# A gated mixer and FFN block: three tiles mixed ahead of the first FFN, mixer four tiles ahead, mixed tiles through DRAM

### What does this kernel compute?

```python
mod = jax.nn.silu(c) @ w_ada + b_ada
shift1, scale1, gate1, shift2, scale2, gate2 = [m[:, None, :] for m in jnp.split(mod, 6, axis=-1)]

h = rms_norm(x, norm1_pre) * (1.0 + scale1) + shift1
z = h @ w_in                                     # 1024 -> 1536
# spatial_gating: u, v = split(gelu(z_a)); u * (w_causal @ layer_norm(v) + b_spatial), chunks of 128
y_a = spatial_gating(z[..., :1024], w_spatial, b_spatial, ln_v_gain, ln_v_bias)
# multiscale_pool: trailing-window means (2, 4, 8, 16) minus the token, a 128x128 product per group
y_b = multiscale_pool(z[..., 1024:], w_pool, b_pool, pool_scale)
mix = jnp.concatenate([y_a, y_b], axis=-1) @ w_out
x = x + gate1 * rms_norm(mix, norm1_post)

h = rms_norm(x, norm2_pre) * (1.0 + scale2) + shift2
f = jnp.square(jax.nn.relu(h @ w_fc1)) @ w_fc2   # 1024 -> 4096 -> 1024
x = x + gate2 * rms_norm(f, norm2_post)
```

### What does the change do?

- Tiles 0, 1 and 2 are mixed before the first FFN, with the stages of two tiles interleaved; tile 3's first norm and transposes too.
- In the FFN of tile 0 the mixers of tiles 3 and 4 run; from then on the mixer is four tiles ahead (tile i+4 in the FFN of tile i), and the second norm of tile i+1 stays at steps 13 to 15 of tile i. The last four FFNs have no mixer in them.
- Tiles 0 and 1 stay in SBUF. Every later tile is stored to DRAM as fp32 after its mixer (a "spill", 1 MB) and loaded again for its FFN.
- The late modulations 0 and 2 are scaled on ScalarE and summed on GpSimd; VectorE keeps number 1. All three now stand before the first FFN; before, the last was inside it.
- Slabs 0 and 1 of fc2 and chunks 2 and 3 of fc1 are asked for after the last late modulation, slabs 2 and 3 after the spill of tile 2, which lies in their buffers. Which FFN writes a slab's bf16 copy changes too (WB).

```diff
+PRE = 3
+AHEAD = 4
+WB = (3, 2, 4, 1, 3, 2, 4, 3, 3, 2, 4, 1, 3, 2, 4, 4)
+STEADY = {3: (1,), 4: (3,), 5: (4,), 6: (5,), 7: (6, 9, 7), 9: (8,), 11: (10,), 12: (11,)}
+NORM2 = {13: 13, 14: 14, 15: 15}
+FIRST = {0: ((3, 5),), 1: ((3, 6), (3, 9), (3, 7)), 3: ((3, 8),), 4: ((3, 10), (3, 11)), 8: ((4, 1),), 9: ((4, 3), (4, 4)),
+         10: ((4, 5), (1, 13)), 11: ((4, 6), (4, 9), (4, 7), (1, 14)), 12: ((1, 15),), 13: ((4, 8),), 14: ((4, 10), (4, 11))}
+def stages(i, jp, nt):
+    if i == 0:
+        return FIRST.get(jp, ())
+    mixed = tuple((i + AHEAD, m) for m in STEADY.get(jp, ())) if i + AHEAD < nt else ()
+    return mixed + (((i + 1, NORM2[jp]),) if jp in NORM2 and i + 1 < nt else ())
...
+        def xm_tile(t):
+            if t < 2:
+                return xb[:, t, :]
+            if t == 2:
+                return fc2buf[:, 2:4, :, :].rearrange("p a j n -> p (a j n)").bitcast(F32)
+            return xb[:, 2, :]
...
-        PAIR_HOME = ((4, 5, 6, 7), (0, 1, 2, 3), (8, 2, 3, 2))
+        PAIR_HOME = ((4, 5, 6, 7), (0, 1, 2, 3), (1, 2, 3, 0))
...
+        def sp_spill(e, t, s):
+            if 2 <= t < NT:
+                e.wait_ge(S["d_res"], 4 * t + 2 * s + 2)
+                at = t * T + s * 128
+                e.dma_start(out=x2s_d[at:at + 128, :], in_=xm(t, s)).then_inc(S["st_m%d" % (t % 6)], 16)
+        def sp_x2_load(e, i):
+            if 2 <= i < NT:
+                e.wait_ge(S["st_m%d" % (i % 6)], 32 * spills(i))
+                e.wait_ge(S["st_x%d" % (i % 2)], 32 * (i // 2))
+                e.dma_start(out=xb[:, i % 2, :].rearrange("p (s d) -> p s d", s=2),
+                            in_=rows2(x2s_d, i)).then_inc(S["l_x%d" % (i % 2)], 16)
...
         def pool_slab(e, G):
...
-            if G == 2:
+            if G < 2:
                 e.wait_ge(S["p_ada"], NB)
+                e.wait_ge(S["p_red"], 3)
+            elif G < 4:
+                e.wait_ge(S["st_m2"], 32)
...
         def pool_fc1(e, c):
-            if c < 3:
-                e.wait_ge(S["p_red"], 1 if c < 2 else 2)
-            else:
-                e.wait_ge(S["d_unit"], 24)
+            e.wait_ge(S["p_red"], 1 if c < 2 else 3)
+            if c == 2:
+                e.wait_ge(S["g_late"], 14)
...
+        def pool_late(e, v):
+            at = 0 if v == 0 else 7
+            for k in range(1, 8):
+                e.wait_ge(S["a_late"], (0 if v == 0 else 8) + k + 1)
+                if k > 1:
+                    e.wait_ge(S["g_late"], at + k - 1)
+                e.tensor_tensor(out=unit(v, 0), in0=unit(v, 0), in1=unit(v, k), op=ALU.add).then_inc(S["g_late"], 1)
...
         def tensor_program(e):
...
+            pe_mix(e, 0, 7)
+            pe_ada(e, 9)
+            pe_ada(e, 10)
+            pe_mix(e, 1, 4)
             e.wait_ge(S["a_wsp"], 1)
             pe_mix(e, 0, 8)
             pe_ada(e, 11)
+            pe_mix(e, 1, 5)
             e.wait_ge(S["l_wout"], 16)
             pe_mix(e, 0, 10)
             pe_mix(e, 0, 11)
+            pe_mix(e, 1, 6)
+            pe_mix(e, 2, 4)
+            pe_mix(e, 1, 7)
             pe_late(e, 0)
+            pe_late(e, 1)
+            pe_mix(e, 2, 5)
+            pe_mix(e, 1, 8)
+            pe_mix(e, 2, 6)
+            pe_mix(e, 1, 10)
+            pe_mix(e, 1, 11)
+            pe_mix(e, 2, 7)
             pe_mix(e, 0, 15)
-            pe_late(e, 1)
+            pe_late(e, 2)
+            pe_mix(e, 2, 8)
+            pe_mix(e, 3, 4)
+            pe_mix(e, 2, 10)
+            pe_mix(e, 2, 11)
             for i in range(NT):
...
-                    if n == 3:
-                        pe_late(e, 2)
-                    if n == 4:
-                        e.wait_ge(S["d_gp"], 6)
-                    if i + 1 < NT:
-                        pe_mix(e, i + 1, jp)
+                    for t, m in stages(i, jp, NT):
+                        pe_mix(e, t, m)
```

More of the change, by code:

```diff
@@ L30, with mixed_by, ffns_before, banks @@
 FB = (4, 5)
+def stages(i, jp, nt):
[3 more added lines that the diff above has]
+    return mixed + (((i + 1, NORM2[jp]),) if jp in NORM2 and i + 1 < nt else ())
+def mixed_by(i, nt):
+    return min(i + AHEAD + 1, nt)
+def ffns_before(t):
+    return max(t - AHEAD, 0)
+def banks(t, m):
+    if t == 1 or (t == 3 and m == 4):
+        return FB
+    return MB
 class Count:
@@ L202, in fc1_home, with n2_banks @@
         def fc1_home(c):
-            return (c + 2) % 4
+            return (2, 3, 1, 0)[c]
+        def n2_banks(i):
+            return (2, 3) if i == 0 else MB
         def rows2(dram, i):
@@ L312, in sync_program @@
                         sp_store(e, i - 1, jp - 3)
-                    if jp == 6 and i + 2 < NT:
-                        sp_x_load(e, i + 2)
+                    if jp == 6:
+                        sp_x2_load(e, i + 1)
+                    if i == 0:
+                        if jp == 0:
+                            sp_spill(e, 2, 0)
+                            sp_spill(e, 2, 1)
+                        if jp in (5, 6):
+                            sp_spill(e, 3, jp - 5)
+                        if jp == 7:
+                            sp_x_load(e, 4)
+                        if jp == 15:
+                            sp_spill(e, 4, 0)
+                    elif jp in (13, 14):
+                        sp_spill(e, t, jp - 13)
                 sp_slab(e, 16 * i + 18)
                 sp_slab(e, 16 * i + 19)
+                if i == 0:
+                    sp_spill(e, 4, 1)
+                if t + 1 < NT:
+                    sp_x_load(e, t + 1)
             for s in range(2):
                 sp_store(e, NT - 1, s)
-            for sl in range(min(3, NT)):
-                e.wait_ge(S["st_x%d" % sl], 32 * len(range(sl, NT, 3)))
+            for sl in range(2):
+                e.wait_ge(S["st_x%d" % sl], 32 * len(range(sl, NT, 2)))
         def pool_slab(e, G):
@@ L363, in gpsimd_program @@
             e.dma_start(out=w_out_sb[:], in_=wout_d.rearrange("p (k n) -> p k n", k=8)).then_inc(S["l_wout"], 16)
-            e.wait_ge(S["p_ada"], NB - 1)
-            for G in range(2):
-                pool_slab(e, G)
             pool_mix(e, 0, 8)
+            pool_late(e, 0)
             pool_fc1(e, 0)
             pool_fc1(e, 1)
-            pool_slab(e, 2)
-            pool_slab(e, 3)
+            pool_mix(e, 1, 8)
+            pool_late(e, 2)
+            pool_slab(e, 0)
+            pool_slab(e, 1)
             pool_fc1(e, 2)
+            pool_fc1(e, 3)
+            pool_mix(e, 2, 8)
             for i in range(NT):
@@ L393, in pe_transposes @@
             for s in range(2):
                 e.wait_ge(S[act_h] if s == 0 else S[dve_h], i + 1)
[L395 to L399, removed]
                 for k in range(8):
-                    ins = e.transpose(out=bank_bf(MB[s])[:, k * 128:(k + 1) * 128],
+                    ins = e.transpose(out=bank_bf(pair[s])[:, k * 128:(k + 1) * 128],
                                       in_=hbf[:, s, k * 128:(k + 1) * 128], identity=ident[:])
-                ins.then_inc(S["p_tr"], 1)
+                ins.then_inc(S[done], 1)
@@ new lines, in pe_norm1, with pe_norm2 @@
+        def pe_norm1(e, t):
+            if t == 1:
+                e.wait_ge(S["d_gp"], 2)
+            elif t == 2:
+                e.wait_ge(S["d_gm"], 4)
+            elif t == 3:
+                e.wait_ge(S["d_gm"], 8)
+            elif t > 4:
+                e.wait_ge(S["a_t2"], t + 1 - AHEAD)
+                e.wait_ge(S["d_t2"], t + 1 - AHEAD)
+            elif t == 4:
+                e.wait_ge(S["d_gm"], 16)
+            pe_transposes(e, banks(t, 4), "a_h1", "d_h1", "p_t1", t)
+        def pe_norm2(e, i):
+            if i == 0:
+                e.wait_ge(S["d_gp"], 4)
+            elif i == 1:
+                e.wait_ge(S["a_vg"], 2 * AHEAD + 2)
+            else:
+                e.wait_ge(S["a_t2"], i)
+                e.wait_ge(S["d_t2"], i)
+                e.wait_ge(S["d_gm"], 4 * mixed_by(i - 1, NT))
+            pe_transposes(e, n2_banks(i), "a_h2", "d_h2", "p_t2", i)
@@ L435, in pe_mix @@
             elif m == 8:
+                if i == AHEAD:
+                    e.wait_ge(S["a_t2"], 2)
+                    e.wait_ge(S["d_t2"], 2)
                 for s in range(2):
@@ L509, in pe_late @@
         def pe_late(e, v):
-            e.wait_ge(S["d_unit"], 8 * v + 8)
+            if v == 1:
+                e.wait_ge(S["d_unit"], 8)
+            else:
+                e.wait_ge(S["g_late"], 7 if v == 0 else 14)
             acc = unit(v, 0)
@@ L595, in tensor_program, with hbf_free @@
                     ins.then_inc(S["p_fc1"], 1)
+                    if n == 2:
+                        e.wait_ge(S["d_gp"], 6)
                     if jp >= 2:
                         pe_fc2(e, i, jp - 2)
-                    if n == 3:
-                        pe_late(e, 2)
-                    if n == 4:
-                        e.wait_ge(S["d_gp"], 6)
-                    if i + 1 < NT:
-                        pe_mix(e, i + 1, jp)
```

(82 more changed lines are left out.)

270 lines of the change are left out of this document (152 added, 118 removed).

### Where does the old version spend its time?

The page is one execution under the profiler, slowest core; times in us unless marked ns, Lnnn a source line. Parts: engine busy times, 40 slices in busy tenths (PEclk is TensorE's granted clock), DMA queues, the critical chain, the costliest instruction groups (busy, mean ns, idle before and its releaser), DMA issues.

```text
span 1383.8 us, 26778 instructions; the slowest of 8 cores (1374.2 to 1383.8 us)
## 1 busy us (share of the span) xinstructions
PE 1289.6 (93%) x8738; PEld 859.2 (62%) x8882; DVE 715.0 (52%) x1909; ACT 514.3 (37%) x1123; POOL 357.9 (26%) x360
## 2 busy tenths in 40 slices
PE   5893479999999999999999999999999999999996
PEld 1462246666767676766667676767676766767674
DVE  1357323646546564646474655556465646455421
ACT  0111212535344343425253534434352535353321
POOL 1010113443333323222222222232222222222231
PEclk9885668999999999999999999999999999999998
DMA  9999985899979686644445453535354443544353
GB/s 224 292 282 236 203 168 77 142 174 150 190 153 197 129 196 147 189 123 142 148 122 165 126 153 122 168 108 164 118 173 126 140 153 120 157 135 121 118 176 105
DMA packets 89755, 219.03 MB, mean 158 GB/s; under 512 B 5906, under 2 KB 6162, under 8 KB 85780
## 3 DMA queue, kind: packets, MB, share of 16 engines
q1 hardware_dynamic: 72180, 174.16, 41.2%
q0 software_dynamic: 17440, 43.16, 21.5%
HBM read 235.29 MB, written 25.17 MB: 188 GB/s over the span
## 4 chain that ended last, share of the span: by engine, by line
PE 90%; DMA 4%; DVE 3%; issue 2%; ACT 0%; SPq 0%; DVEq 0%; POOL 0%; ACTq 0%; POOLq 0%
PE ps L593 32%; PE ps L472 31%; PE ps L452 8%; PE ps L426 4%; PE ps L416 4%; PE ps L432 4%; DMA fc_sb<-wada 2%; PE ps L401 2%; PE ps L494 1%; DMA fc_sb<-wadb 1%; PE ps L488 1%; DVE fc_sb L905 1%; DMA fc2buf<-w_fc 1%; PE ps L440 1%; DVE xb L905 1%
## 5 line engine op out<-in xcount | busy, mean ns | idle before, releaser
L593 PE MATMUL ps<-hP,fc_sb 128*128 128x256 bf16 x4096 | 489.9, 275 | 4.2 <-ACT hP L618 4.2
L379 POOL TENSOR_TENSOR hid<-rl 128x512 bf16<-128x512 f32 x256 | 273.6, 1069 | 794.2 <-ACT rl L708 788.7
L472 PE MATMUL ps<-fc2buf,hid 128*128 128x512 bf16 x1936 | 468.3, 381 | 7.2 <-POOL hid L379 0.8
L593 PEld LDWEIGHTS ps<-hP,fc_sb 128*128 128x128 bf16 x4096 | 402.3, 99 | 92.3 <-issue 7.0
L472 PEld LDWEIGHTS ps<-fc2buf,hid 128*128 128x128 bf16 x2048 | 200.5, 98 | 194.0 <-issue 9.3
L708 ACT ACTIVATE rl<-ps 128x512 f32<-128x512 f32 x256 | 153.5, 600 | 389.3 <-PE ps L593 386.5
L452 PE MATMUL ps<-w_out_sb,yT 128*128 128x512 bf16 x496 | 118.3, 388 | 8.4 <-DVE tmp L860 7.4
L618 ACT ACTIVATE hP<-ps,mc 128x128 bf16<-128x128 bf16 x256 | 92.9, 467 | 60.8 <-PE ps L401 51.2
L452 PEld LDWEIGHTS ps<-w_out_sb,yT 128*128 128x128 bf16 x512 | 50.7, 99 | 70.9 <-issue 14.3
L673 ACT ACTIVATE junk<-ps 128x512 bf16<-128x512 f32 x64 | 38.2, 597 | 145.4 <-PE ps L452 145.4
L757 DVE TENSOR_SCALAR hP<-ps,mc 128x128 bf16<-128x128 bf16 x256 | 67.5, 336 | 44.1 <-PE ps L401 43.0
(11 more groups left out here) (95 smaller groups left out, 1007.5 us busy)
## 6 DMA issues: line engine op xcount, KB each, us to landing
fc2buf<-fc2s SPq DMA_DIRECT2D x200, 512.0 KB, 4.4
fc2buf<-w_fc POOLq DMA_DIRECT2D x56, 512.0 KB, 8.0
xb<-x SPq DMA_DIRECT2D x16, 1024.0 KB, 8.0
out<-xb SPq DMA_DIRECT2D x32, 512.0 KB, 6.5
fc_sb<-wada SPq DMA_DIRECT2D x12, 1024.0 KB, 38.0
fc_sb<-wadb SPq DMA_DIRECT2D x11, 1024.0 KB, 21.9
fc_sb<-w_fc POOLq DMA_DIRECT2D x4, 2048.0 KB, 24.7
fc2s<-fc2buf SPq DMA_DIRECT2D x16, 512.0 KB, 7.5
```

What stands on the lines that cost most here:

```text
L379: e.tensor_tensor(out=hid[:, jp % 3, :], in0=rl[:, jp % 2, :], in1=rl[:, jp % 2, :], op=ALU.mult).then_inc(S["g_hid"], 1)
L472: ins = e.matmul(ps[:, 2 * s + hf, :], lhsT=hid[:, jp % 3, jj * T + s * 128:jj * T + (s + 1) * 128], rhs=fc2buf[:, sl, jj, hf * 512:(hf + ...
L593: ins = e.matmul(ps[:, FB[jp % 2], jj * T:(jj + 1) * T], lhsT=fc1_sb[:, fc1_home(jp // 4), k, (j % 8) * 128:(j % 8 + 1) * 128], rhs=h2T[:, ...
```

### How long did it take before?

| | before |
|---|---|
| median of 3 runs | 1386.69 us (1384.88 to 1564.14) |
| the profiled execution | 1385.53 us |
| its span on core 0, the slowest | 1383.8 us |
| spans of the 8 cores | 1374.2 to 1383.8 us |
| mean granted TensorE clock, core 0 | 0.954 of full speed |
| busy, PE / DVE / ACT / POOL | 93% / 52% / 37% / 26% of the span |

### What was expected?

TensorE was taken as the limit once FFNs run, and ahead of them the chain of waits on the late modulation weights. The sum was 1386.7 - 37 + 18 + 2 = about 1370 us, range 1351 to 1392.

### Faster or slower?

Run time went up by 6.8%.

| | before | after |
|---|---|---|
| median of all runs | 1386.8 us (1384.9 to 1564.1) | 1482.1 us (1477.8 to 1508.5) |
| ratio of the times | 1 | 1.0682, 95% interval 1.0647 to 1.0717 |
| the profiled execution | 1385.5 us | 1480.7 us |
| span of the slowest core | 1383.8 us (core 0) | 1479.2 us (core 5) |
| mean granted TensorE clock of that core | 0.954 | 0.940 |

The kernel became 6.8% slower.

The account below looks back on a forecast made before the run.

Parts of the forecast that it names:

- 37 us of TensorE work out of the FFN phase: Mixers of tiles 1 and 2 leave the FFN phase for TensorE's idle time ahead of it: 37 us less.
- 18 us of later start: Ahead of the first FFN: late weights, three mixers and tile 3's transposes stand before it, so it begins 18 us later.
- 2 us of waiting in the first FFN: In FFN 0: slabs 2 and 3 of fc2 wait for tile 2's spill, adding 2 us.
- FFN 0 begins near 202: Start of FFN 0: last weights near 172 us, then 30 us of tile 2's gate, norm and output product; before, 184.
- some 20 us of relief: VectorE ahead of the first FFN: 16 late additions go to ScalarE and GpSimd, saving it some 20 us.
- less was to be asked of DMA beside the weights: Late weights' loads: part of the FFN weights is asked for later, so the last land near 172 rather than 178.
- off the path: FFN phase: spills and reloads, some 28 MB while DMA is half idle, were to cost no time.
- The strongest way to the other side: Weights at 185, VectorE's steps push FFN 0 to 220, 20 us of stalls: 1406 us; slower by over 2%: 0.08.

### Why was the prediction wrong?

The prediction was 1370 us, 1.2% faster; the kernel took 1482 us. Its sum had three terms: 37 us of TensorE work out of the FFN phase, 18 us of later start, 2 us of waiting in the first FFN. The first was right, the other two were mis-sized by 56 and 54 us. (FFN 0 is the first FFN, that of tile 0. FFN starts and lengths, and the times of the weights, are means of the 8 cores.)

- **The work moved: right.** Two mixers were put at 37 us. In the trace an FFN with a mixer takes 75.2 us and one without 56.5, so two are 37.4 us.
- **The start of the first FFN: 18 us said, 74 us measured.** The step that failed was "FFN 0 begins near 202": the last late weights land near 172 us and 30 us of dependent steps follow. It began at 255.1 us, the last late weights landed at 198.1 us, and 57.0 us lay between. (Before, the second FFN starts at 256.3 us, so the first one began in effect at 256.3 - 75.2 = 181.1 us.) Three things were missed in it.
  - The late additions that went from VectorE to GpSimd were booked as some 20 us of relief. While GpSimd added, VectorE's two-input instructions took 2.3 us and more in place of 0.44. With these 14 additions cut to 8 columns the first FFN started 21.0 us earlier and the kernel took 1460.7 us, so what they cost is about as much as the relief that was booked.
  - VectorE's order of steps for the three mixers sets the start, and not the landing of the weights. On the chain that ended last there is no late weight's load ahead of the first FFN. With VectorE's own late sum moved ahead of tile 1's pooling, and TensorE's products behind the first two sums moved up as well, the last weights landed at 173.2 us, about as predicted, and the first FFN still began at 244.7 us.
  - The late landing was explained wrongly too: less was to be asked of DMA beside the weights. DMA was not short, since from 120 to 140 us it moved nothing. The weights were asked for only at 165 us, as their homes are freed by a sum that VectorE's program has behind stages of tiles 1 and 2. This load comes on the chain once the sums are short: with all late sums at 8 columns the weights were asked for at 148.4 us and landed at 185.3 us, and the first FFN started at 223.2 us, 31.9 earlier than with the sums whole, but still 38.0 us behind the landing. Without tiles 1 and 2's pooling as well request and start came another 8.0 us earlier.
- **Waiting in the FFNs: 2 us said, 56 us measured** (30.5 in FFN 0, 12.3 in FFN 1, 13.4 in FFNs 2 to 8; for FFN 0 that is above the 93.9 us of an FFN with two mixers in it). The 2 us were for the slabs behind tile 2's spill, and for these TensorE waited 3.1 us on the slowest core. The step that failed was that spills and reloads are "off the path", since DMA is half idle there on average. What counts is not their bandwidth but that tiles 3 to 15 are mixed in one buffer. The next tile's load can only start when the last residual of the tile before is done and stored, and its norm stands behind it. With the x loads of tiles 4 and 5 left out, FFN 1 lost its whole excess (82.9 to 75.2 us), FFN 0 11.0 us, and the kernel took 1446.4 us, against 1463.3 with them. The store ahead of the load, which looks like the culprit on the chain, is the smaller part: with the load made independent of it FFN 0 fell by 3.3 us, FFN 1 by 4.8 and FFNs 2 to 8 by 3.1, and the kernel took 1469.0 us (a single time). The load's place in SyncE's order, behind slab loads that wait for the last fc2 steps, was worth 5.5 us in FFNs 2 to 8 (10.5 to 5.0).
- **No term for the clock.** Some 9 of the 56 us are TensorE's own work, slower at the lower clock that it has behind a stop (granted 0.78 to 0.83 from 300 to 360 us).
- **The strongest way to the other side** (weights at 185, first FFN at 220, 20 us of stops, 1406 us) named the right places, in half their size. Its chance of 0.08 was too low: nothing in the rows stood against the chain being longer, as only durations had been added up and not the order of five engines' programs.

The main cause of the measured outcome is thus in two parts of like weight. The stretch ahead of the first FFN, which was to be filled, grew by 74 us while it took in 37 us of work, because VectorE's order of dependent steps sets it and not TensorE's free time: cutting the late sums alone gives back 32 of the 74. And mixing four tiles ahead through one buffer is behind some 34 of the 56 us that the FFNs lose: without the store wait, the late place and tiles 4 and 5's loads, the time falls from 1480.7 to 1446.4 us. With these three left out, the late sums on 8 columns and tile 1's second norm ahead of tile 4's pooling, the kernel took 1415.0 us, still 2.0% over the kernel before.

Left open: what the remaining 45 us of late start consist of was read off the chain (the late weights' load of 34 us and the steps behind it), and only the pooling in it was tested. The 14 us that FFN 0 keeps above its 93.9 us (107.8) were traced to VectorE and ScalarE having two mixers' steps in one FFN; making tile 1's second norm first moved that wait and gave 2 us. Spreading the two mixers otherwise was not tried, nor a second buffer for the mixed tiles, nor the late additions left on VectorE. The change also moves which FFN writes a slab's bf16 copy; no kernel tests this alone, and with the x loads out of the way 7 us of excess stay in FFNs 2 to 8, where TensorE waits for slabs.

### What carries over to other kernels?

An idle engine ahead of a loop is not free room: see first which engine's order of dependent steps makes it idle, and count what the moved work adds to that engine and to the requests that wait behind it in program order. When a lookahead is bought with a round trip through DRAM, count the buffers at the point where the new tile begins: with one buffer, residual, store, load, norm and transposes are in line, however idle DMA is. Before work goes from VectorE to GpSimd, look at what VectorE does at that time: here the 21 us that the additions cost there are as much as the some 20 us that they were to save. And when a load looks late, see whether anything waits for it: here the weights landed 25 us earlier in one kernel and the start moved by 10.

### What was not expected of the hardware?

- VectorE's instructions on one column per partition waited for GpSimd just as long ones did: beside the second run of additions, from 192 us on, three of 128x1 took 1.81 to 2.13 us, where their like takes 0.16.
- Two engines adding side by side gained little over one after the other: with VectorE's eight-step sum moved next to GpSimd's seven additions, both were done in 24.5 us, where one after the other is 27.5 us (9.7 + 17.8). VectorE's steps took 3.0 us in place of 1.29 (20.98 us for seven), GpSimd's 3.1 in place of 2.5 (21.98 us for seven).
- Taking a 1 MB load out from behind the two 0.5 MB stores ahead of it brought it in by half of what it began earlier: in the mean of the cores it began 8.7 us earlier and landed 4.3 us earlier, counted from the start of the FFN, since it then took 14.2 us in place of 9.8.
